# Attention scores issued three steps ahead of their use instead of two, with four probability tiles

**Trace summary.** The page is one execution under the profiler, slowest core; times in us unless marked ns, Lnnn a source line. Parts: engine busy times, 40 slices in busy tenths (PEclk is TensorE's granted clock), DMA queues, the critical chain, the costliest instruction groups (busy, mean ns, idle before and its releaser), DMA issues.

```text
span 2315.7 us, 36278 instructions; the slowest of 8 cores (2300.5 to 2315.7 us)
## 1 busy us (share of the span) xinstructions
PE 2112.8 (91%) x10912; PEld 1001.9 (43%) x10912; DVE 1078.1 (47%) x2074; ACT 1049.6 (45%) x2233; POOL 150.3 (6%) x243
## 2 busy tenths in 40 slices
PE   5788889979999989999899998999899997999898
PEld 2343344434444434444344444444444443444343
DVE  4354255533545335455455535564445524345333
ACT  3442544426454364553533354443654545544312
POOL 2000000000000000000000000000000000000000
PEclk9778999989999999999999999999999999999999
DMA  9658969974767513335334532345133541233243
GB/s 188 104 103 141 185 126 191 212 210 119 172 175 198 183 40 119 110 121 191 129 133 137 193 126 83 137 153 195 66 136 119 196 155 61 92 110 137 110 145 128
DMA packets 100338, 325.62 MB, mean 141 GB/s; under 512 B 7400, under 2 KB 61048, under 8 KB 73792
## 3 DMA queue, kind: packets, MB, share of 16 engines
q0 software_dynamic: 80784, 239.43, 39.8%
q1 hardware_dynamic: 19376, 83.89, 10.1%
HBM read 330.70 MB, written 47.19 MB: 163 GB/s over the span
## 4 chain that ended last, share of the span: by engine, by line
PE 71%; ACT 8%; DMA 7%; DVE 7%; issue 6%; ACTq 0%; DVEq 0%; POOL 0%; SPq 0%; POOLq 0%
PE pbank L817 18%; PE pbank L809 16%; PE pbank L649 8%; PE pbank L761 4%; PE pbank L695 4%; PE pbank L769 4%; PE pbank L687 4%; PE pbank L801 4%; PE pbank L653 3%; DMA sb_wsl<-w_in 3%; ACT sb_xn L838 2%; ACT sb_PT L881 2%; PE pbank L643 1%; DMA sb_wsl<-wcopy 1%; DVE sb_x L1109 1%
## 5 line engine op out<-in xcount | busy, mean ns | idle before, releaser
L881 ACT ACTIVATE sb_PT<-pbank 128x512 bf16<-128x512 f32 (+3 forms) x640 | 327.6, 532 | 428.8 <-DVE pbank L1039 344.5
L809 PE MATMUL pbank<-sb_hAC,sb_wsl 128*128 128x512 bf16 (+2 forms) x2240 | 486.6, 366 | 33.5 <-DVE sb_hAC L985 32.7
L817 PE MATMUL pbank<-sb_wsl,sb_big 128*128 128x512 bf16 x2048 | 473.6, 379 | 4.3 <-DVE sb_big L1119 2.8
L1109 DVE TENSOR_TENSOR sb_x<-pbank,sb_x 128x512 f32<-128x512 f32 x376 | 257.1, 688 | 273.3 <-PE pbank L817 180.3
L809 PEld LDWEIGHTS pbank<-sb_hAC,sb_wsl 128*128 128x128 bf16 x2240 | 210.7, 99 | 263.0 <-issue 48.9
L817 PEld LDWEIGHTS pbank<-sb_wsl,sb_big 128*128 128x128 bf16 x2048 | 197.6, 97 | 238.4 <-issue 9.9
L695 PE MATMUL pbank<-sb_PT,sb_VA 128*128 128x512 bf16 (+3 forms) x640 | 223.4, 351 | 38.9 <-ACT sb_PT L881 38.4
L1119 DVE TENSOR_TENSOR sb_big<-sb_rtmp 128x512 bf16<-128x512 bf16 x256 | 108.6, 425 | 313.0 <-ACT sb_rtmp L941 312.5
L941 ACT ACTIVATE sb_rtmp<-pbank 128x512 bf16<-128x512 f32 x256 | 152.1, 597 | 214.6 <-PE pbank L809 212.1
L649 PE MATMUL pbank<-sb_hAC,sb_wsl 128*128 128x512 bf16 x1024 | 237.7, 389 | 3.6 <-DMA sb_wsl<-w_in 2.1
L687 PE MATMUL pbank<-sb_QTx,sb_KTx 73*128 73x512 bf16 (+3 forms) x640 | 224.2, 352 | 8.1 <-ACT sb_glrT L867 5.6
(11 more groups left out here) (134 smaller groups left out, 1896.3 us busy)
## 6 DMA issues: line engine op xcount, KB each, us to landing
sb_wsl<-wcopy POOLq DMA_DIRECT2D x176, 1024.0 KB, 5.4
wcopy<-sb_wsl SPq DMA_DIRECT2D x28, 1024.0 KB, 7.5
out<-sb_x SPq DMA_DIRECT2D x32, 512.0 KB, 5.6
sb_wsl<-w_in POOLq DMA_DIRECT2D x15, 1024.0 KB, 17.7
sb_xt<-x SPq DMA_DIRECT2D x29, 512.0 KB, 5.1
sb_x<-x SPq DMA_DIRECT2D x28, 512.0 KB, 10.2
sb_wsl<-w_up POOLq DMA_DIRECT2D x12, 1024.0 KB, 11.4
sb_wsl<-w_down POOLq DMA_DIRECT2D x12, 1024.0 KB, 14.5
```

The source lines that it names most:

```text
L809: i = e.matmul(bank[:, c0:c1], wk[:, k, cb * 128:(cb + 1) * 128], hAC[:, HC, k, c0:c1], start=k == 0, stop=k == 7)
L817: i = e.matmul(bank[:, :], big[:, k, tsl], wk[:, k, :], start=k == 0, stop=k == 7)
L881: e.activation(PT[:, j.n % 3, j.c:512], bank[:, j.c:512], AF.Exp).then_inc(S["ex.act"], 1)
L1109: e.tensor_tensor(xs, bank[:, :], xr, ALU.add).then_inc(S[j.kind + ".dve"], 1)
```

**Timings so far.**

| what | value |
|---|---|
| time, 3 runs | 2336.35 us median (2328.21 to 2495.42) |
| profiled execution: its own time | 2317.39 us |
| span of its slowest core (core 5), of all eight | 2315.7 us, 2300.5 to 2315.7 us |
| mean granted TensorE clock of the cores | 0.969 to 0.982 of full speed |
| TensorE busy (matmul) | 2112.8 us, 91% |
| VectorE busy | 1078.1 us, 47% |
| ScalarE busy | 1049.6 us, 45% |
| score and probability matmuls | 640 of each, 224.2 and 223.4 us |

**Computes.**

```python
h = rms_norm(x, norm_mix[l]); proj = h @ w_in[l]          # [*, 3088]
qa, ka, va, qg, kg, vg, glr, rg = jnp.split(proj, offsets, axis=-1)
# moba_attention, 8 heads of 64: each query sees its own block of 256 keys (causal)
# and the top 3 past blocks by q . mean(k_block); T5 relative bias on every score
s = q @ k.T * scale + table_t[:, rel_bucket(d)]; s = where(selected and causal, s, -inf)
o_a = softmax(s) @ v
o_g = gla_chunked(...)                                     # gated linear attention, 4 heads
x = x + concat[o_a, rms_norm(o_g) * silu(rg)] @ w_out[l]
x = x + cross_attention(rms_norm(x), mem) @ w_xo[l]        # 4 heads, 256 memory tokens
x = x + square(relu(rms_norm(x) @ w_up[l])) @ w_down[l]    # hidden 4096
out = rms_norm(x, norm_final)
```

**Change tried.** Three scores instead of two are issued before the first probability matmul, and each later step issues the score of three steps on. The PT buffer gets a fourth tile, and the tile index is taken modulo 4. The generator has one more `yield`, which the filler's count of attention steps takes into account.

```diff
@@ attention(i)
         score(1)
         yield
+        score(2)
+        yield
         for idx in range(len(iters)):
-            if idx + 2 < len(iters):
-                score(idx + 2)
+            if idx + 3 < len(iters):
+                score(idx + 3)
@@ filler(i)
-        return Filler(attention(i), 8 * (4 * (i % NG) + 4) + 2, linear(i, norms), ...)
+        return Filler(attention(i), 8 * (4 * (i % NG) + 4) + 3, linear(i, norms), ...)
@@ build
-        PT = sb("PT", [128, 3, G], BF16)
+        PT = sb("PT", [128, 4, G], BF16)
@@ pe_program, pv
-                    e.matmul(bank[:, j.c:512], VA[...], PT[:, j.n % 3, j.c:512],
+                    e.matmul(bank[:, j.c:512], VA[...], PT[:, j.n % 4, j.c:512],
@@ act_program, ex
-                    e.activation(PT[:, j.n % 3, j.c:512], bank[:, j.c:512], AF.Exp).then_inc(S["ex.act"], 1)
+                    e.activation(PT[:, j.n % 4, j.c:512], bank[:, j.c:512], AF.Exp).then_inc(S["ex.act"], 1)
```

More of the change, by code:

```diff
@@ L324, in filler @@
             return Filler(iter(()), 0, iter(()), 0, totals.get(i))
-        return Filler(attention(i), 8 * (4 * (i % NG) + 4) + 2, linear(i, norms), 2 + 4 * (9 if norms else 7), totals.get(i))
+        return Filler(attention(i), 8 * (4 * (i % NG) + 4) + 3, linear(i, norms), 2 + 4 * (9 if norms else 7), totals.get(i))
     def memory_kv(slot, between):
@@ L694, in pe_program @@
                     v0 = (j.h % 2) * 64
-                    e.matmul(bank[:, j.c:512], VA[:, j.t, j.h // 2, v0:v0 + 128], PT[:, j.n % 3, j.c:512],
+                    e.matmul(bank[:, j.c:512], VA[:, j.t, j.h // 2, v0:v0 + 128], PT[:, j.n % 4, j.c:512],
                              start=j.t == 0, stop=j.t == 4 * j.g + 3).then_inc(S["pv.pe"], 1)
```

**Forecast.** The prediction took TensorE as the bound, busy for 2112.8 of 2315.7 us. It counted 26 us of wait gone less 6 us, about 20 us gained, giving 2316 us, 8 in 10 between 2295 and 2342 us.

**After the run.** Run time went down by 1.4%.

The changed kernel takes 2296.89 us (median of 4 runs, lowest 2293.3 us) against 2332.28 us (median of 4 runs, the three above and one more). The ratio is 0.9857, with a 95% interval of 0.9821 to 0.9892: about 33 us or 1.4% faster. The profiled execution took 2298.41 us, its cores 2276.0 to 2296.9 us. The changed kernel's lines stand two further down: L689 is the score matmul, L1041 the bias add, L883 the exp, L697 the probability matmul.

What follows compares the result with a forecast made beforehand.

Steps and rivals of the forecast that it cites:

- The term for the wait: TensorE's wait before the probability matmul for the exp, 38.4 us in 40 places: two thirds, 26 us, would go.
- Who makes the exp late: On diagonal tiles, ScalarE's exp idles 344.5 us behind VectorE's bias add, itself in line behind other VectorE work.
- The term for what comes back: 6 us taken off the gain: earlier exps in ScalarE's in-order line can hold up an activation feeding another group.
- The two waits that the prediction kept: Up projection's wait for its normalized input, 32.7 us, and the input transposes', 33.6 us, would stay.
- The sum: Whole kernel: 26 us of wait gone less 6 us coming back, about 20 us gained, 0.9%.
- The way to the other side: Earlier exps wait on ScalarE for bias adds, relu comes late, 256 up projection evictions lose 0.1 us each: 2360 us.

**Why the prediction was right: the wait for the exp went, and more than thought came back as other waits.**

**The outcome and its cause.** The kernel went from 2332.28 to 2296.89 us (ratio 0.9857), and the prediction was 2316 us within 2295 to 2342 us: 20 us gained, where about 33 us were measured, 2 us inside the quick end of the range. The main cause is the one it named: TensorE stood before the probability matmul for a late exp, 38.8 us per core, and a score issued one step earlier took this down to 5.2 us. With the probability matmuls in the same places and the fourth tile, but the old lead, the wait was 46.3 us on the slowest core and the kernel took 2330 to 2335 us, no faster than before (2322 to 2324 us on the same chip). With the longer lead in the attention of the fourth group of each sequence alone (g = 3), it took 2296.59 us, ratio 0.9897. (A stage runs from the first matmul of one group's output projection to that of the next; the attention of the next group, g = 0 to 3, is strewn into it. The opening is what lies ahead of the first.) The two g = 3 stages hold 128 attention steps each, where the others hold 32 to 96, and so the most wait: 10.7 and 11.9 us against 0.4 to 4.5 us elsewhere. They became 13 us shorter each, of which 9 and 8 us are idle time; time at half clock fell by 4.3 and 6.4 us, worth about half of that. The last 2 us of each are the restarts, by an estimate: a matmul that follows a wait counts 0.38 us in the trace, while four in a row take 1.02 us, so each further one 0.21 us; TensorE stood still 10 and 12 times less in these stages, at 0.17 us each.

**The term for the wait: too small.** The prediction counted on two thirds of the wait, 26 us. Measured were 33.6 us of 38.8 us. A lead of one step is 0.2 to 0.4 us where steps stand back to back, but about 2.2 us where a group of eight matmuls lies between (scores started at 941.56 and 943.73 us in the trace); with waits of at most 3.4 us and 0.9 us in the mean, most were covered whole.

**Who makes the exp late: right for two thirds.** The prediction put it on VectorE's bias add. With the add left out and the old lead, the wait fell from 38.8 to 13.2 us, not to nothing. In all that was left the exp had waited for nothing but the instruction ahead of it on ScalarE; in the trace of the kernel before, 11 of the 38.8 us were already of this kind. The longer lead took this too: without the add the kernel went from 2265.12 to 2253.52 us with it. That run also leaves out 111 us of VectorE work, so its whole time is no measure of the wait.

**The term for what comes back: far too small.** The prediction took off 6 us for exps that hold up ScalarE's line. Idle time between TensorE's matmuls fell by 13.5 us per core (188.9 to 175.4 us) while the wait for the exp fell by 33.6 us, so 20 us came up elsewhere: 12 us in the two stages with the attention of the second group (g = 1) and 6 us in the opening. In the opening 4.4 us of the wait went and the idle time still grew by 1.7 us; which part of this is the lead's is open, since two kernels with the lead of before in the opening differ there by 5 us (185.5 us, without the two cores that had a granted clock of 0.81 there, and 190.3 us). In the g = 1 stages the kernel lost 15 us outright, 9 us of it idle time. With the longer lead in g = 1 alone it was slower, 2342.87 us, ratio 1.0054; with the longer lead everywhere else it took 2288.15 us, ratio 0.9829, below the 0.9857 of the full change, though the two intervals overlap. The two waits that the prediction kept did stay nearly as they were: on the slowest core the up projection's went from 32.7 to 33.7 us, the input transposes' from 33.6 to 37.6 us.

The trace shows how such a loss is made, in the cross attention of stage 5, the second g = 1 stage. First the kernel before, core 1 (start, duration, engine, line; in brackets the idle time before it and its releaser). L929 is the cross attention's exp, L787 the matmul that sums it:

```profile
1373.00 0.59 ACT L887 ACTIVATE sb_rl<-pbank 64x512 f32<-64x512 f32 x1
1373.68 0.63 ACT L889 ACTIVATE sb_rl<-sb_rl 64x512 f32<-64x512 f32 x1
...
1378.40 0.60 ACT L881 ACTIVATE sb_PT<-pbank 128x512 bf16<-128x512 f32 x1 [1.76 <-DVE pbank L1039]
...
1378.89 1.08 ACT L929 ACTIVATE sb_PTx<-pbank 128x512 bf16<-128x512 f32 x2
...
1380.12 0.59 PE L787 MATMUL pbank<-sb_PTx,sb_ones_b 128*128 128x512 bf16 x2 [0.44 <-ACT sb_PTx L929]
...
1380.55 1.02 PE L795 MATMUL pbank<-sb_PTx,sb_vx 128*128 128x512 bf16 x4
```

Then the changed kernel, core 1, at the same point:

```profile
1354.56 0.60 ACT L883 ACTIVATE sb_PT<-pbank 128x512 bf16<-128x512 f32 x1 [1.76 <-DVE pbank L1041]
...
1355.18 0.59 ACT L889 ACTIVATE sb_rl<-pbank 64x512 f32<-64x512 f32 x1
...
1355.86 0.63 ACT L891 ACTIVATE sb_rl<-sb_rl 64x512 f32<-64x512 f32 x1
...
1356.52 1.08 ACT L931 ACTIVATE sb_PTx<-pbank 128x512 bf16<-128x512 f32 x2
...
1357.74 0.69 PE L789 MATMUL pbank<-sb_PTx,sb_ones_b 128*128 128x512 bf16 x2 [1.90 <-ACT sb_PTx L931]
...
1358.23 1.91 PE L797 MATMUL pbank<-sb_PTx,sb_vx 128*128 128x512 bf16 x4
```

In both, an exp of a diagonal tile holds ScalarE's line idle for 1.76 us until VectorE has added the bias. Before, the two activations that end a head (its sum's reciprocal, 0.59 and 0.63 us) had run five microseconds earlier. After the change they are queued behind the held exp and ahead of the cross attention's exps, so these start 1.96 instead of 0.49 us after the held exp's start, and TensorE waits 1.90 instead of 0.44 us. The clock then falls: the next four matmuls take 1.91 instead of 1.02 us. The kernel with the old lead and the probability matmuls in their new places has the head's end at the new place too, but the exp ahead of it is not a held one, and the wait there is 0.41 us (its core 1):

```profile
1383.47 0.58 ACT L882 ACTIVATE sb_PT<-pbank 128x512 bf16<-128x512 f32 x1
...
1384.07 0.59 ACT L888 ACTIVATE sb_rl<-pbank 64x512 f32<-64x512 f32 x1
...
1384.76 0.63 ACT L890 ACTIVATE sb_rl<-sb_rl 64x512 f32<-64x512 f32 x1
...
1385.41 1.08 ACT L930 ACTIVATE sb_PTx<-pbank 128x512 bf16<-128x512 f32 x2
...
1386.64 0.59 PE L788 MATMUL pbank<-sb_PTx,sb_ones_b 128*128 128x512 bf16 x2 [0.41 <-ACT sb_PTx L930]
```

Without the bias add the g = 1 stages stay within 0.6 us under the longer lead. So at this place it takes both, a held exp and a head's end behind it. The Trainium skill, "Perfetto Trace Analysis", section "Tensor Engine Instruction (MATMUL, LD_WEIGHTS)", says that ScalarE, VectorE and GpSimd take their instructions strictly first in, first out; the trace agrees for ScalarE, since the head's end starts only after the exp that was held for 1.76 us.

The same wait stands in both g = 1 stages and is not peculiar to core 1: per core it went from 0.5 us in each to 2.0 and 1.9 us, was 2.0 and 1.9 us with the longer lead in g = 1 alone (there, too, 1.87 us on core 1 behind an exp held for 1.76 us), and 0.5 and 0.4 us with the old lead in the new places. This place is shown. The other small waits of the g = 1 stages (the input transposes waiting for an exp, 1.3 and 1.1 us; the down projection for its relu and square, 1.2 and 0.8 us more) also come with the longer lead in g = 1 alone and hardly with the old lead in the new places, but they were not followed instruction by instruction. And not all of the first g = 1 stage's 7 us is the lead's: with the old lead in the new places it was 4.4 us longer than before.

**The sum: near in the profile by luck.** Predicted were 26 less 6, 20 us. The profiled executions differ by 21.2 us in the mean span of the cores, but not by the terms of the sum: the wait gave 7.6 us more than counted and 14 us more than counted came back, which leaves 13.5 us of idle time. The other 8 us are matmul time (2097.4 to 2089.5 us busy per core), for which the prediction had no term. Less time at half clock is not their source, since it rose from 92.9 to 103.5 us. TensorE stood still 37 times less per core, by the estimate of 0.17 us each 6 us. Cores 4 and 5 of before ran the opening at a granted clock of 0.81 and were busy there for 148 and 150 us, the other six for 133 us, which is 4 us per core in the mean of eight. Against these stand up to 5 us for the added time at half clock. The remaining 3 us stay open. And as those two openings were 11 us longer than the others, some 3 of the 21 us are a disturbance of that one execution and no gain.

The timed runs differ by 33 us. The 12 us between are in good part the profiled execution of before, which was a quick one in spite of that disturbance: the mean span of its cores was 2308.4 us, while nine other executions of the same kernel, on two chips, had 2310.3 to 2319.4 us. The three of the changed kernel had 2287.1 to 2287.2 us. So the stage table gives the gain rather too small; in which stages the other executions of before are slower, no trace shows.

**The way to the other side did not come.** Predicted was a loss of 0.1 us at each of the 256 up projection evictions. The up projection's waits did not grow with its evictions. The held-up line of ScalarE did cost time, but at the cross attention and at single places, not evenly.

**What to carry to other kernels.**

When a producer is issued one step earlier, compare the mean length of the waits with the time between two steps to see how much of them it covers, and then look along the in-order line of each engine that the step passes through: what now stands behind an instruction that is held? The gain lies where the steps are densest (with the longer lead in two of nine stages alone the ratio was 0.9897, with it everywhere 0.9857), and the lead can be set per stage: with three steps everywhere but in the g = 1 attention the kernel was at 0.983 instead of 0.986 of before, with overlapping intervals. An exp whose input passes through a second engine held what stood behind it here. Leaving that path out gave more than hiding it (ratio 0.9745 with the add left out, 0.9857 with it hidden), but the first also drops the add's own work and its result, so it is a bound and not an alternative. And look at the granted clock core by core before two profiles are compared stage by stage: here two cores of one of them had 0.81 in the opening.

**What the runs showed of the hardware.**

The granted clock of TensorE fell to 1.2 GHz after a wait of 1.90 us that came on top of several shorter ones (four matmuls then took 1.91 us instead of 1.02 us), and the same matmuls at the same point after a wait of 0.44 us ran at full clock. In 15 us around that place the granted clock was 0.90 after and 1.00 before:

```profile
1370.00:1385.00 15.00, 11.98 (x60) 5.31 (x59) 5.78 (x12) 9.88 (x21) 0.53 (x1) 1.00 0.21 72
```

```profile
1346.00:1361.00 15.00, 12.36 (x57) 5.32 (x57) 5.00 (x12) 10.54 (x23) 0.53 (x1) 0.90 0.22 72
```

The columns are window, length, busy us of TensorE, its weight loads, VectorE, ScalarE and GpSimd, granted clock, DMA share and GB/s; the first is core 1 before, the second core 1 after.

A granted clock between the two levels also occurred: 0.81, on cores 4 and 5 of the profiled execution before for 132 and 122 us, and in the closing stage of the kernel with the longer lead in g = 3 alone on cores 6 and 7, whose stage took 221.5 and 216.1 us instead of 192 us. The other cores had none of it in those stretches.
